# Layer norms of a two-layer encoder step: mean summed into all partitions, reciprocal kept as columns and spread from a repeated column

## The chip, the cores and the metric

One core of one Trainium2 chip runs the whole kernel in one launch. TensorE does the matrix products, VectorE (DVE) and ScalarE (ACT) the elementwise work, GpSimd (POOL) a part of it, SyncE starts the DMAs. The metric is the device time of the launch in microseconds. Lower is better.

## What is computed

A two-layer encoder step on 640 tokens (512 of a prompt, 8 x 16 of samples) with 1024 features, all in float32. Each layer is a half feed-forward block, a mixer (attention over a band in layer 0, attention over selected keys in layer 1), and a second half feed-forward block. After each of these six stages comes a layer norm; the change is about these six alone.

```python
def layer_norm(x, g, b):
    mu = jnp.mean(x, axis=-1, keepdims=True)
    var = jnp.mean(jnp.square(x - mu), axis=-1, keepdims=True)
    return (x - mu) * lax.rsqrt(var + 1e-5) * g + b

def half_ffn_block(x, wg, wu, wd, g, b):
    return layer_norm(ALPHA * x + 0.5 * swiglu(x, wg, wu, wd), g, b)

# for each of 2 layers, with D_MODEL 1024 and D_FF 2816
x = half_ffn_block(x, ...)                 # norm 0, norm 3
x = layer_norm(ALPHA * x + mixer(x), ...)  # norm 1, norm 4
x = half_ffn_block(x, ...)                 # norm 2, norm 5
```

## The kernel before

**Layout.** The activations `xres` stay in SBUF transposed: 128 features on the partitions, KD = 8 blocks of features d = 0 to 7, T = 640 tokens along the free dimension. A mean over features is therefore a sum over the 128 partitions and over the eight blocks. Products run at float32 accuracy as three reduced-precision products of a high and a low part: ACT copies the high part (`wh`, `whx`, `xh`, `xbh`; helper `high`, line 888, and `split_high`, line 849), DVE or POOL subtracts it to get the low part (`wl`, `wlx`, `xl`, `xbl`; `low`, line 1204, and lines 708, 724, 731).

**Order.** Each engine has its own program, written out by hand in one order, and waits on semaphores. There is no scheduler: what stands behind a waiting instruction on its engine waits too. `ffn` runs a feed-forward block with seven products in place of eight per pair of tiles, for which DVE first forms sums of weight quarters (`sums`, lines 1194 to 1199). `down` runs the output projection of a mixer.

**Ahead of a norm.** In the last eight output steps d = 0 to 7 before a norm, TensorE finishes block d, DVE adds it to the residual (`xres`, line 1282 in a feed-forward block, 1159 in a projection), adds the block into `zsum` (1289 or 1164), ACT squares it into `sq` (948 or 859) and DVE adds the square into `qsum` (1292 or 1167). Both sums are zeroed before d = 0. Block 7 isn't added into `zsum`; TensorE takes it by itself.

**The norm.** `statistics` on TensorE takes column sums (line 1745): five groups of 128 tokens as stationary operand against a column `ones` of 1/1024, for `zsum`, then for block 7 (the mean), then for `qsum` (the mean square). The results are columns: 128 tokens on the partitions, 5 columns. DVE copies the mean (1308), squares it (1310), lays it on diagonals (`on_diagonals`, 1302: identity times the column, 128 x 640), later forms the variance (1317); ACT takes the root (972), DVE the reciprocal (1319) and lays that on diagonals too. TensorE spreads each of the two over all partitions by a product with `one`, a 128 x 128 tile of ones (line 1759, four instructions each time two passes: 512 and 128 tokens). DVE then centres block k (1328) and scales block k (1335) in turn, and ACT applies gain and bias twice (978 or 980 into the high part for the next product, 981 into `xres`). Norms 1, 2 and 4 are followed by a feed-forward block (`split` set), norms 0 and 3 by projections, norm 5 by the output.

**Weights of the next stage.** Seven operands q = 0 to 6 of the following feed-forward block are prepared around a norm: before norms 1 and 4 (`between` in `down`), DVE makes the low parts 0 to 2 right before the residual add of block 7; the low parts 3 to 6 are made inside `norm`, two behind the first diagonals and two behind the second. Before norm 2 it is the same, with `sums` at d = 3 and 4. ACT copies the high parts 3 to 6 behind its square of block 7, ahead of the root, for which it loads another function table.

The names `big` and `ps` in the profile are the scratch tile that holds `zsum`, `qsum`, the diagonals and `sq`, and the PSUM.

## Time and profile before

| what | us |
|---|---|
| median of 3 runs | 2751.98 |
| lowest and highest of them | 2751.28, 2756.24 |
| the profiled execution | 2754.45 |
| its span, first to last instruction | 2752.7 |

The time outside the span is 1.75 us. The mean granted TensorE clock over the span is 0.966 of full speed. The busiest engine is PE with 2586.0 us (94%), then DVE with 1745.7 us (63%), ACT with 1184.1 us (43%) and POOL with 359.7 us (13%). The page's chain of work that ended last goes back from the last instruction to what released each piece; its share by engine tells whose work sets the end. PEclk in a row is the clock that TensorE was granted: 1.00 is 2.4 GHz, 0.50 is 1.2 GHz. PE is the product part of TensorE, PEld the loading of its stationary operand. A float32 product shows as two records for one instruction.

### The profile page before, as it was taken

Reading aid. Unit: us, or ns where it says so; the run is one execution under the profiler, and the core shown is the slowest. Engines: PE = TensorE matmul, PEld = TensorE weight load, DVE = VectorE, ACT = ScalarE, POOL = GpSimd, SP = SyncE. Lnnn points to the kernel's source line nnn. Section 1 sums busy time; section 2 is a strip of 40 time slices with the busy share of each in tenths; the row PEclk is TensorE's granted clock in tenths of the full one; section 3 lists DMA queues with packets and bytes.
Section 4 is the critical chain, followed back from the end, with each engine's and each line's share of the span. In section 5 each row is a group of like instructions: output and inputs, shape, how many; then the busy total and the mean of one; then the engine's idle time right before and its main releaser. Section 6 shows DMA issues by size and latency. Waiting matters only on the chain.

```text
span 2752.7 us, 47292 instructions
## 1 busy us (share of the span) xinstructions
PE 2586.0 (94%) x17816; PEld 2423.4 (88%) x17816; DVE 1745.7 (63%) x3061; ACT 1184.1 (43%) x2273; POOL 359.7 (13%) x406
## 2 busy tenths in 40 slices
PE   6999999998888899999989999999987998999998
PEld 6999998997557799999979999987874697999997
DVE  6766667112656876666787666673855577766666
ACT  5444444323542554444465444443254525444444
POOL 4000000433312200000010000012246221000000
PEclk9999999999999899999989999999999998999998
DMA  2323322233393122222213222222130621222222
GB/s 93 107 96 111 106 82 62 71 113 110 114 314 129 58 81 85 77 90 80 77 31 97 73 85 85 82 57 49 51 93 13 152 61 62 93 62 77 85 77 62
DMA packets 260480, 241.05 MB, mean 88 GB/s; under 512 B 13777, under 2 KB 235201, under 8 KB 260289
## 3 DMA queue, kind: packets, MB, share of 16 engines
q1 hardware_dynamic: 260288, 238.47, 28.1%
q8 instruction: 123, 2.02, 0.3%
q14 instruction: 69, 0.56, 0.1%
HBM read 223.46 MB, written 14.98 MB: 87 GB/s over the span
## 4 chain that ended last, share of the span: by engine, by line
PE 81%; issue 5%; DVE 4%; ACT 4%; POOL 3%; DMA 2%; SPq 0%; DVEq 0%; POOLq 0%; ACTq 0%
PE ps L1695 37%; PE ps L1706 21%; PE ps L1626 12%; PE ps L1636 1%; PE ps L1795 1%; DMA raw<-in_ffn_w_up 1%; PE ps L1808 1%; PE ps L1785 1%; PE ps L1852 1%; POOL xbl L731 1%; PE ps L1838 1%; PE ps L1868 1%; PE ps L1759 1%; PE ps L1889 1%; ACT wh L888 1%
## 5 line engine op out<-in xcount | busy, mean ns | idle before, releaser
L1695 PE MATMUL ps<-xbh,wh 128*128 128x320 f32 x1392 | 432.5, 311 | 21.5 <-issue 21.5
L1695 PE MATMUL ps<-xbl,wh 128*128 128x320 f32 x1392 | 431.8, 310 | 0.0
L1695 PE MATMUL ps<-xbh,wl 128*128 128x320 f32 x1392 | 431.2, 310 | 0.0
L1695 PE MATMUL ps<-xbl,whx 128*128 128x320 f32 x1008 | 311.7, 309 | 0.0
L1695 PE MATMUL ps<-xbh,whx 128*128 128x320 f32 x1008 | 311.6, 309 | 0.0
L1695 PE MATMUL ps<-xbh,wlx 128*128 128x320 f32 x1008 | 311.5, 309 | 0.0
L1282 DVE SCALAR_TENSOR_TENSOR xres<-xres,ps 128x640 f32<-128x640 f32 x192 | 157.5, 820 | 233.6 <-PE ps L1706 233.6
L708 POOL TENSOR_TENSOR wl<-raw,wh 128x1024 fp32r<-128x1024 f32 x56 | 141.1, 2521 | 1162.2 <-ACT wh L849 1162.2
L1695 PEld LDWEIGHTS ps<-xbh,wh 128*128 128x128 f32 x1392 | 264.5, 190 | 22.5 <-issue 22.5
L1695 PEld LDWEIGHTS ps<-xbl,wh 128*128 128x128 f32 x1392 | 264.3, 190 | 0.0
L1695 PEld LDWEIGHTS ps<-xbh,wl 128*128 128x128 f32 x1392 | 264.1, 190 | 0.0
L888 ACT ACTIVATE wh<-s_buf 128x512 fp32r<-128x512 f32 x224 | 140.5, 627 | 171.5 <-PE ps L1706 139.7
L888 ACT ACTIVATE whx<-raw 128x512 fp32r<-128x512 f32 (+1 forms) x228 | 139.3, 613 | 165.4 <-PE ps L1706 86.3
L1204 DVE TENSOR_TENSOR wl<-raw,wh 128x512 fp32r<-128x512 f32 (+1 forms) x228 | 153.6, 674 | 86.8 <-ACT wh L888 76.1
L888 ACT ACTIVATE wh<-raw 128x512 fp32r<-128x512 f32 (+1 forms) x228 | 139.6, 614 | 149.7 <-PE ps L1706 101.9
L1204 DVE TENSOR_TENSOR wlx<-raw,whx 128x512 fp32r<-128x512 f32 (+1 forms) x228 | 154.1, 679 | 75.5 <-ACT whx L888 74.2
L1706 PE MATMUL ps<-hh,wh 128*128 128x320 f32 x800 | 183.8, 310 | 13.1 <-DVE xres L1282 7.4
L1695 PEld LDWEIGHTS ps<-xbh,wlx 128*128 128x128 f32 x1008 | 189.6, 188 | 0.0
L1695 PEld LDWEIGHTS ps<-xbl,whx 128*128 128x128 f32 x1008 | 189.2, 188 | 0.0
L1695 PEld LDWEIGHTS ps<-xbh,whx 128*128 128x128 f32 x1008 | 189.2, 188 | 0.0
L1626 PE MATMUL ps<-xh,wh 128*128 128x320 f32 x800 | 183.0, 310 | 2.5 <-POOL wl L708 2.0
L1706 PE MATMUL ps<-hl,wh 128*128 128x320 f32 x800 | 183.0, 309 | 0.0
(296 smaller groups left out, 5616.3 us busy)
## 6 DMA issues: line engine op xcount, KB each, us to landing
raw<-in_ffn_w_gate SPq DMA_DIRECT2D x44, 1024.0 KB, 5.4
raw<-in_ffn_w_up SPq DMA_DIRECT2D x44, 1024.0 KB, 5.4
raw<-in_ffn_w_down SPq DMA_DIRECT2D x80, 512.0 KB, 3.5
a_kc<-in_cache_a_k SPq DMA_DIRECT2D x16, 1024.0 KB, 5.4
a_vc<-in_cache_a_v SPq DMA_DIRECT2D x16, 1024.0 KB, 5.2
raw<-in_a_w_in SPq DMA_DIRECT2D x24, 512.0 KB, 3.8
raw<-in_b_w_in SPq DMA_DIRECT2D x16, 512.0 KB, 3.8
skewed<-tab SPq DMA_DIRECT2D x16, 328.0 KB, 6.0
```

Of the source, the lines that this page charges most:

```text
L708: nc.gpsimd.tensor_tensor(wl[s][:, 0:kt, :], raw[s][:, 0:kt, :], wh[s][:, 0:kt, :].bitcast(F32), ALU.subtract).then_inc(w_lo[s], 1)
L731: nc.gpsimd.tensor_tensor(x_block(xbl, k), x_res(k), x_block(xbh, k).bitcast(F32), ALU.subtract).then_inc(xl_ready, 1)
L888: nc.scalar.activation(high_of(q)[:, 0:tiles_of(q), :], weights_of(q), ACT.Copy).then_inc(f_hi, 1)
L1204: nc.vector.tensor_tensor(low_of(q)[:, 0:k, :], weights_of(q), high_of(q)[:, 0:k, :].bitcast(F32), ALU.subtract).then_inc(f_lo, 1)
L1282: nc.vector.scalar_tensor_tensor(out=two(z), in0=two(z), scalar=ALPHA if g == 0 else 1.0, in1=ps[:, b:b + 2, 0:TH], op0=ALU.mult, op1=ALU. ...
L1626: mm = nc.tensor.matmul(ps[:, 2 * s + c, 0:TH], w[:, k, :], x[:, k, TH * c:TH * (c + 1)], start=k == 0 and j == 0, stop=k == kt - 1 and j ...
L1636: mm = nc.tensor.matmul(ps[:, 2 * s + c, 0:TH], w[:, k, :], x[:, k, TH * c:TH * (c + 1)], start=k == 0 and w is wh[s] and x is xh, stop=la ...
L1695: mm = nc.tensor.matmul(ps[:, bank, 0:TH], w[:, k, :], xb[:, x, k, :], start=starts and k == 0 and i == 0, stop=k == KH - 1 and i == 2, sk ...
L1706: mm = nc.tensor.matmul(ps[:, b + c, 0:TH], w[:, k, :], x[:, k, TH * c:TH * (c + 1)], start=k == 0 and i == 0, stop=k == tiles - 1 and i == 2)
L1759: mm = nc.tensor.matmul(spread_ps[i][:, lo:hi], one[:], diag[:, i, lo:hi], start=True, stop=True)
L1785: nc.tensor.matmul(ps[:, 2 * (u % 2) + r, 0:P * (qt + 1)], mix["qT"][rows, t, P * qt:P * (qt + 1)], keys, start=True, stop=True).then_inc( ...
L1795: mm = nc.tensor.transpose(ps[:, 4 + r, P * k:P * (k + 1)], prob_buf(m, u, r)[:, P * k:P * (k + 1)], ident[:])
```

## The change

In words:

- `one` now holds 1/1024, and the mean is summed straight into all partitions: TensorE multiplies `one` with `zsum` (640 tokens) and then with block 7 (640 tokens) into one PSUM region. The first diagonals are gone.
- The columns are still taken, for the variance: `zsum`, `qsum`, block 7, and now the square of block 7 by itself, so that DVE adds neither block 7 nor its square. The sums start from blocks 0 and 1 without zeroing.
- The reciprocal stays a column. TensorE spreads it with the column repeated 128 times as stationary operand against the identity, five products of 128 tokens. The second diagonals are gone.
- DVE centres three blocks before it waits for the spread reciprocal, and stays three ahead.
- A tiny root on `ready` after the square of block 6 makes ACT load the root's table there.
- High and low parts of the next weights move: five low parts (0 to 4) are made before the residual add of block 7, two (5 and 6) behind it. For norm 2 the `sums` move to d = 1 and 2.
- The loops of `down` on DVE and ACT are written out.

The core of the diff:

```diff
+    NSUM = KD - 2
-            nc.gpsimd.memset(one[:], 1.0).then_inc(s_const, 1)
+            nc.gpsimd.memset(one[:], 1.0 / D).then_inc(s_const, 1)
...
+            def square_of(n, d, norm):
+                act.wait_ge(out_taken[d % 2], n + 2)
+                if d >= 2:
+                    act.wait_ge(qsum_done, NSUM * norm + max(d - 2, 1))
+                nc.scalar.activation(sq[:, d % 2, :], xres[:, d, :], ACT.Square).then_inc(sq_done, 1)
+                if d == KD - 2:
+                    load_root()
+            def load_root():
+                nc.scalar.activation(ready[:], eps[:], ACT.Sqrt)
             def down(base, norm, f):
+                for i in range(DOWN):
+                    for s in range(2):
+                        d = 2 * i + s
+                        if i < DOWN - 1:
+                            split_high(s, base + i + 1, KD)
+                        elif s == 0:
+                            high(f, 0)
+                        else:
+                            for q in range(1, 5):
+                                high(f, q)
+                        square_of(base + i, d, norm)
+                for q in range(5, RING):
                     high(f, q)
...
             def to_ffn(f):
                 def finish(d):
+                    for q in {3: (0,), 4: (1,), 5: (2,), 6: (3, 4), 7: (5, 6)}.get(d, ()):
+                        high(f, q)
...
+            def add_stats(L, d, taken, count):
+                if d < KD - 1:
+                    dve.wait_ge(taken, count)
+                    if d:
+                        if d > 1:
+                            dve.wait_ge(zsum_done, NSUM * L + d - 1)
+                        nc.vector.tensor_tensor(zsum, xres[:, 0, :] if d == 1 else zsum, xres[:, d, :],
+                                                ALU.add).then_inc(zsum_done, 1)
+                        dve.wait_ge(sq_done, L * KD + d + 1)
+                        if d > 1:
+                            dve.wait_ge(qsum_done, NSUM * L + d - 1)
+                        nc.vector.tensor_tensor(qsum, sq[:, 0, :] if d == 1 else qsum, sq[:, d % 2, :],
+                                                ALU.add).then_inc(qsum_done, 1)
             def down(base, norm, f):
...
+                        if i == DOWN - 1:
+                            sums(f, s, 0)
+                            if s:
+                                for q in range(5):
+                                    low(f, q)
...
             def norm(L, last=False, split=None):
+                def centre(k):
+                    nc.vector.tensor_tensor(xres[:, k, :], xres[:, k, :], spread_ps[0], ALU.subtract).then_inc(centred, 1)
                 if split:
                     low(split, 5)
                     low(split, 6)
+                dve.wait_ge(cols_done, 2 * L + 1)
+                nc.vector.tensor_copy(mean_c[:], ps[:, 7, 0:TT]).then_inc(mc_done, 1)
...
+                nc.vector.reciprocal(rstd[:], std[:]).then_inc(rstd_done, 1)
+                dve.wait_ge(mean_done, L + 1)
+                for k in range(3):
+                    centre(k)
+                dve.wait_ge(spread, L + 1)
+                for k in range(KD):
+                    if k + 3 < KD:
+                        centre(k + 3)
+                    dve.wait_ge(centred, L * KD + k + 1)
+                    if k >= 2:
+                        dve.wait_ge(x_ready, (L + 1) * KD + k - 1)
+                    nc.vector.tensor_tensor(sq[:, k % 2, :], xres[:, k, :], spread_ps[1], ALU.mult).then_inc(scaled, 1)
...
             def statistics(L, taken, count):
+                def sums(i, of, first):
+                    for lo, hi in ((0, 512), (512, T)):
+                        mm = nc.tensor.matmul(spread_ps[i][:, lo:hi], one[:], of[:, lo:hi], start=first, stop=not first)
+                    return mm
+                pe.wait_ge(zsum_done, NSUM * (L + 1))
+                columns(7, zsum, True)
+                pe.wait_ge(qsum_done, NSUM * (L + 1))
+                columns(6, qsum, True)
                 pe.wait_ge(taken, count)
+                columns(7, xres[:, KD - 1, :], False).then_inc(cols_done, 1)
+                pe.wait_ge(sq_done, KD * (L + 1))
+                columns(6, sq[:, 1, :], False).then_inc(cols_done, 1)
+                sums(0, zsum, True)
+                sums(0, xres[:, KD - 1, :], False).then_inc(mean_done, 1)
+                pe.wait_ge(rstd_done, L + 1)
+                for j in range(TT):
+                    mm = nc.tensor.matmul(spread_ps[1][:, P * j:P * (j + 1)], rstd[:, j:j + 1].to_broadcast([P, P]), ident[:],
+                                          start=True, stop=True)
+                mm.then_inc(spread, 1)
```

How the instructions stand. First TensorE at norm 1, between the last product of the projection and the first of the feed-forward block; `ones,big` are column sums of `zsum` or `qsum` or a square, `big,one` a spreading. Before:

```order
L1745 MATMUL ps<-ones,big 128x1 x5
L1745 MATMUL ps<-ones,xres 128x1 x5
L1745 MATMUL ps<-ones,big 128x1 x5
L1759 MATMUL ps<-big,one 128x512
L1759 MATMUL ps<-big,one 128x128
L1759 MATMUL ps<-big,one 128x512
L1759 MATMUL ps<-big,one 128x128
L1686 MATMUL ps<-xbh,whx 128x320
```

And now:

```order
L1731 MATMUL ps<-ones,big 128x1 x10
L1731 MATMUL ps<-ones,xres 128x1 x5
L1731 MATMUL ps<-ones,big 128x1 x5
L1727 MATMUL ps<-big,one 128x512
L1727 MATMUL ps<-big,one 128x128
L1727 MATMUL ps<-xres,one 128x512
L1727 MATMUL ps<-xres,one 128x128
L1747 MATMUL ps<-ident,rstd 128x128 x5
L1668 MATMUL ps<-xbh,whx 128x320
```

Fifteen column products became twenty, and where two spreadings stood there are now two sums of the mean's parts and behind them the spreading of the reciprocal.

Second DVE at the same norm, from the low parts ahead of the residual add of block 7 on. Before:

```order
L1204 TENSOR_TENSOR wlx<-raw,whx 128x512 x3
L1159 SCALAR_TENSOR_TENSOR xres<-xres,ps 128x640
L1167 TENSOR_TENSOR big<-big 128x640
L1308 COPY mean<-ps 128x5
L1310 TENSOR_TENSOR mean<-mean 128x5
L1302 TENSOR_TENSOR big<-ident,mean 128x640
L1204 TENSOR_TENSOR wl<-raw,wh 128x512
L1204 TENSOR_TENSOR wl<-s_buf,wh 128x512
L1317 TENSOR_TENSOR var<-ps,mean 128x5
L1319 RECIPROCAL rstd<-std 128x5
L1302 TENSOR_TENSOR big<-ident,rstd 128x640
```

And now:

```order
L1203 TENSOR_TENSOR wlx<-raw,whx 128x512 x3
L1203 TENSOR_TENSOR wl<-raw,wh 128x512
L1203 TENSOR_TENSOR wl<-s_buf,wh 128x512
L1180 SCALAR_TENSOR_TENSOR xres<-xres,ps 128x640
L1203 TENSOR_TENSOR wl<-su_buf,wh 128x512
L1203 TENSOR_TENSOR wl<-s_buf,wh 128x512
L1300 COPY mean_c<-ps 128x5
L1302 TENSOR_TENSOR m<-mean_c 128x5
L1305 TENSOR_TENSOR var<-ps,m 128x5
L1307 RECIPROCAL rstd<-std 128x5
L1294 TENSOR_TENSOR xres<-xres,ps 128x640 x4
L1318 TENSOR_TENSOR big<-xres,ps 128x640
```

Two low parts moved ahead of the residual add (line 1159 before, 1180 now), the last `qsum` add and both diagonals are gone, and four centrings stand ahead of the first scaling (line 1335 before, 1318 now).

## Rows read from the trace of the kernel before

**Rows 1.** The page: share of the span by engine, and the chain that ended last
```profile
PE 2586.0 (94%) x17816; PEld 2423.4 (88%) x17816; DVE 1745.7 (63%) x3061; ACT 1184.1 (43%) x2273; POOL 359.7 (13%) x406
...
PE 81%; issue 5%; DVE 4%; ACT 4%; POOL 3%; DMA 2%; SPq 0%; DVEq 0%; POOLq 0%; ACTq 0%
```

**Rows 2.** Windows, the six norms: stretch, us, busy by engine, granted clock, DMA
```profile
466.80:477.48 10.68, 8.25 (x40) 5.71 (x38) 7.45 (x11) 3.27 (x4) 4.07 (x2) 0.69 0.34 98
917.61:926.84 9.23, 8.58 (x40) 5.84 (x38) 7.67 (x15) 4.40 (x7) 0.00 (x0) 0.70 0.00 1
1377.92:1389.33 11.41, 9.11 (x40) 6.68 (x38) 9.75 (x19) 4.40 (x7) 0.00 (x0) 0.70 0.00 0
1838.78:1849.46 10.68, 8.26 (x40) 5.73 (x38) 7.44 (x10) 3.27 (x4) 4.06 (x2) 0.70 0.38 98
2265.80:2275.03 9.23, 8.50 (x40) 5.76 (x38) 7.77 (x16) 4.40 (x7) 0.00 (x0) 0.71 0.00 1
2725.48:2733.86 8.38, 7.46 (x40) 5.27 (x38) 5.27 (x10) 2.32 (x3) 0.00 (x0) 0.79 0.00 0
```

**Rows 3.** Timeline, PE, norm 0: start, us, engine, line, operation, [idle <- releaser]
```profile
466.80 1.17 PE L1745 MATMUL ps<-ones,big 128*128 128x1 f32 x10
467.87 1.28 PE L1745 MATMUL ps<-ones,xres 128*128 128x1 f32 x10
469.55 1.27 PE L1745 MATMUL ps<-ones,big 128*128 128x1 f32 x10 [0.40 <-DVE big L1292]
472.74 4.63 PE L1759 MATMUL ps<-big,one 128*128 128x512 f32 x8 [1.91 <-DVE big L1302]
```

**Rows 4.** Timeline, DVE, norm 0: the first centrings and the first scaling
```profile
475.27 1.55 DVE L1328 TENSOR_TENSOR xres<-xres,ps 128x640 f32<-128x640 f32 x2 [1.10 <-PE ps L1759]
477.48 0.82 DVE L1335 TENSOR_TENSOR big<-xres,ps 128x640 f32<-128x640 f32 x1 [0.65 <-PE ps L1759]
```

**Rows 5.** Line 1302, the diagonals: count, shortest, median and longest ns, first, last
```profile
L1302 DVE TENSOR_TENSOR big<-ident,mean x6: 820/821/3001, 469.7 to 2728.4; 128x640 f32<-128x640 f32 x6
```

**Rows 6.** Windows, parts of norms 0 and 1 at one granted clock
```profile
470.80:477.48 6.68, 4.66 (x9) 2.26 (x8) 4.53 (x7) 0.38 (x2) 1.20 (x1) 0.50 0.44 129
917.61:921.30 3.69, 3.34 (x31) 3.25 (x29) 2.74 (x7) 2.63 (x5) 0.00 (x0) 1.00 0.01 2
921.40:926.84 5.44, 5.14 (x10) 2.48 (x9) 4.83 (x9) 1.67 (x3) 0.00 (x0) 0.50 0.00 0
```

**Rows 7.** Timeline, DVE, around the last residual add of norm 1
```profile
915.81 1.89 DVE L1204 TENSOR_TENSOR wlx<-raw,whx 128x512 fp32r<-128x512 f32 x3
917.81 0.82 DVE L1159 SCALAR_TENSOR_TENSOR xres<-xres,ps 128x640 f32<-128x640 f32 x1
```

**Rows 8.** Timeline, ACT, norm 1: square, last weight copy, table load, root
```profile
918.67 0.74 ACT L859 ACTIVATE big<-xres 128x640 f32<-128x640 f32 x1 [4.36 <-DVE xres L1159]
...
920.87 0.61 ACT L888 ACTIVATE wh<-s_buf 128x512 fp32r<-128x512 f32 x1
921.50 1.28 ACT L972 ACT_TABLE_LOAD   x1
922.79 0.30 ACT L972 ACTIVATE std<-var,eps 128x5 f32<-128x5 f32 x1
```

**Rows 9.** Timeline, DVE, around the last residual add of norm 2
```profile
1378.20 1.89 DVE L1204 TENSOR_TENSOR wlx<-raw,whx 128x512 fp32r<-128x512 f32 x3
1380.01 0.81 DVE L1282 SCALAR_TENSOR_TENSOR xres<-xres,ps 128x640 f32<-128x640 f32 x1
```

**Rows 10.** Timeline, PE, norm 2: the first column sum
```profile
1377.92 1.17 PE L1745 MATMUL ps<-ones,big 128*128 128x1 f32 x10
```

**Rows 11.** Timeline, PE, norm 5: a spreading at full clock, a group of transposes
```profile
2729.37 1.47 PE L1759 MATMUL ps<-big,one 128*128 128x512 f32 x4
...
2742.02 2.80 PE L1979 MATMUL ps<-ident,xres 128*128 128x128 f32 x10 [0.61 <-ACT xres L981]
```

**Rows 12.** Timeline, PE, norm 1: where the products run on without a pause
```profile
943.38 0.42 PE L1690 MATMUL ps<-xbl,whx 128*128 128x320 f32 x1 [1.53 <-POOL xbl L731]
```

More of the change, by code:

```diff
@@ L1169, in clear_sums @@
-            def clear_sums():
-                nc.vector.memset(zsum, 0.0).then_inc(zsum_done, 1)
-                nc.vector.memset(qsum, 0.0).then_inc(qsum_done, 1)
-            def down(base, first, norm, f):
-                clear_sums()
-                with dve.Fori(0, DOWN - 1) as i:
-                    down_step(i + base, i, first, norm)
-                sums(f, 0, 0)
-                def between():
-                    sums(f, 1, 0)
-                    for q in range(3):
-                        low(f, q)
-                down_step(base + DOWN - 1, DOWN - 1, first, norm, final=True, between=between)
+            def add_stats(L, d, taken, count):
[11 more added lines that the diff above has]
+                                                ALU.add).then_inc(qsum_done, 1)
@@ new lines, in down @@
+            def down(base, norm, f):
+                for i in range(DOWN):
+                    for s in range(2):
+                        d, z = 2 * i + s, xres[:, 2 * i + s, :]
+                        if i == DOWN - 1:
[3 more added lines that the diff above has]
+                                    low(f, q)
+                        dve.wait_ge(mm_done[s], base + i + 2)
+                        nc.vector.scalar_tensor_tensor(out=two(z), in0=two(z), scalar=ALPHA, in1=out2(s),
+                                                       op0=ALU.mult, op1=ALU.add).then_inc(out_taken[s], 1)
+                        add_stats(norm, d, out_taken[s], base + i + 2)
@@ L1595, in _ @@
             attention(0)
-            down(a_out, True, 1, 1)
+            down(a_out, 1, 1)
             norm(1, split=1)
```

127 lines of the change are left out of this document (22 added, 105 removed).

## The prediction

> **What bounds the kernel now.** I read the page first: PE is busy 94% of the span and carries 81% of the chain that ended last [rows 1]. So a change that touches no large product can only matter where PE runs out of products. The six norms are such places: between its last product and the first one of the next stage PE does nothing but column sums and spreadings, and the next stage's first product needs a scaled block. I take as one norm the stretch from the first column sum to the first scaling on DVE. The windows give 10.68, 9.23, 11.41, 10.68, 9.23 and 8.38 us for norms 0 to 5, 59.61 us by addition, 2.2% of the span [rows 2]. That is all the change can win or lose, but for what it shifts by its moved weights.
>
> Does a shift of the first scaling shift the end one for one? Behind it ACT and POOL work through eight blocks, and PE takes them as they come. In norm 1 the first scaling is at 926.84 (the end of that stretch) and PE runs on without a pause from 943.38, behind a wait for POOL [rows 2, 12], 16.54 us later. That chain (eight blocks on ACT, then POOL) is not edited, and DVE only feeds it. I take one for one.
>
> Then the timelines of one norm. In norm 0, column sums of one operand take 1.07 us (466.80 to 467.87); three such groups run with a pause each, then PE waits 1.91 us for the diagonals and spreads twice in 4.63 us [rows 3]. DVE began centring at 475.27 and scaled at 477.48, each right behind a spreading; the longest of the six mean diagonals took 3001 ns, the median one 821 [rows 3 to 5]. The windows also show the clock: 1.00 for the column sums, 0.50 from 470.80 on in norm 0 and from 921.40 on in norm 1 [rows 6].
>
> **The change part by part.** I write S for the time at which the new sums of the mean can start, counted from the first column sum.
>
> *Column sums.* There are now four groups, all ahead of the sums of the mean. Two of them (`zsum`, `qsum`) need nothing of block 7, but in norm 0 the old first group started only when the last product was through, so the second one pushes block 7 behind it. S = 4 x 1.07 = 4.28 us if no operand is late. The square of block 7 isn't: ACT's square takes 0.74 us, beside a group of 1.07 [rows 8].
>
> *Sums of the mean.* Two times 640 tokens against `one`, the same shapes as line 1759 had: 4.63 us at half clock [rows 3]. At full clock one spreading took 1.47 us, of which the start of the next need not wait for the tail; I take 2.4 for both [rows 11]. Before, only one such piece stood ahead of the centring; the second is the price of leaving out the diagonals.
>
> *Spreading the reciprocal.* A repeated column as stationary operand isn't in the trace. Below it is bounded by a group of column sums, five loads with one-token products, 1.07 us; above by five transposes of 128 x 128, 2.80 us at half clock [rows 3, 11]. It has five loads and 128 tokens each, as the transposes: I take 2.80 at half clock and 1.4 at full. The reciprocal is ready by then: copy, square, variance, root and reciprocal are all small and run beside the sums of the mean. In norms 0 and 3 the little square reads two SBUF operands while POOL subtracts, and may be held as the diagonals of 3001 ns were against 821; such a wait, 2.2 us, still ends under the 4.63 us [rows 5].
>
> *First scaling.* Behind the spreading one centring (0.73 us from one to the next: two took 1.55 with 0.82 for the last) [rows 4] still precedes it. At half clock it comes at S + 4.63 + 2.80 + 0.73 = S + 8.16. At full clock DVE is last: S + 2.4 + four centrings of 0.73 = S + 5.3.
>
> *What moves.* In norms 1 and 4 DVE came out of three low parts of 1.89 us at 917.7 and started the residual add at 917.81 without idling [rows 7]. Two more ahead of it are 2 x 0.63 = 1.26 us, on the path: I put the add at 918.95, and block 7's columns at 919.80, behind its 0.82 us. S becomes 4.33, hardly more than 4.28, since the two free groups of column sums fill 2.14 us. So this delay is nearly covered; if the columns were cheaper it would cost 1.2. The two low parts left behind the add hide under the sums. In norm 2 the add came at 1380.01 behind three low parts that began at 1378.20, when the products had ended at 1377.92 [rows 9, 10]: DVE was late. With `sums` two steps earlier it catches up, but the low parts 3 and 4 now need high parts that ACT makes behind the moved table load. The add lies between 1378.1 (products) and 1380.0 (as before); I take 1379.0, which gives block 7's columns at 1379.9 and S = 4.1. In norms 0, 3 and 5 nothing is moved ahead of the add.
>
> *Table load.* It takes 1.28 us, and in norm 1 the root was held up by it, since it stood behind four copies, the last of them at 920.87 [rows 8]. Now it is gone from there; but the root no longer ends last, so this wins nothing. The load starts 0.02 us after the copy before it ends and the root follows it at once [rows 8]. The Trainium skill ("ScalarE: Activation LUTs", What ACT_TABLE_LOAD costs) adds about 1.38 us of drain to each switch of sets; the trace shows none around this load. By the page the moved load would make norm 2 about 1.4 us later than I say.
>
> *Gone at no gain.* Twelve zeroings, the adds of d = 0 and of the last square: DVE waits for PE in those steps, or nobody waits for it. The last `qsum` add did stand ahead of the third column group, and is paid back by the square's own group.
>
> **The sum.** With the clock at half from S on, a norm lasts S + 8.16. Norms 0 and 3: 12.44 against 10.68, +1.76 each. Norms 1 and 4: 12.49 against 9.23, +3.26 each. Norm 2: 12.26 against 11.41, +0.85. Norm 5: 12.44 against 8.38, +4.06. Together +14.95 us. The half clock need not last all the way: the half stretch of norm 0 was 6.68 us within the window [rows 6], and PE is now busy without a break, so I let it end after some 6.7 us, at about S + 6.6. That leaves 0.8 us of the spreading at full clock, 0.4 us saved in each norm: 6 x 0.4 = 2.4. In some executions it will end later or earlier. **Forecast: +12 us.** The profiled execution took 2754.45 with a span of 2752.7, 1.75 outside; the same with the change would be 2766.5. The median of the three runs is 2751.98, and I hang the forecast on it: **2764.0 us**, 0.4% slower.
>
> **The rivals.**
>
> *The clock stays up.* If PE's unbroken work keeps the clock at full through the norm, each lasts S + 5.3: 9.6 in norms 0, 1, 3, 4 and 5, 9.4 in norm 2. That is -1.1, +0.4, -2.0, -1.1, +0.4 and +1.2, together -2.2 us: **2749.8**, no slower than before. It decides when the clock does not fall before the sums of the mean. Against it: in norm 1 PE was busy 3.34 of 3.69 us with column sums, the clock 1.00, and right behind it the clock was 0.50 [rows 6]; the new kernel has one group of columns more there, not fewer. A variant in which it falls but returns after half of the dense work ends near 2758. The Trainium skill ("TensorE: Matmul & The Clock Gate", Why this matters for your kernels) says that drops in mid-kernel are avoided by leaving PE no long idle gap between bursts of products. By this rule the clock stays up, and the sum is this rival's; the row above speaks against it, since there was no such gap in norm 1 either.
>
> *The gain is real and larger.* DVE loses its diagonals, 3.0 us once and 0.8 us at the median, and two table loads leave the path. If the columns of `zsum` and `qsum` turned out hidden beside the last products, S would fall by 2.1 us in norms 0, 3 and 5; with a full clock that makes -2.2 - 6.4 = -8.6: **2743**. Against it: in norm 0 the group for `zsum` could not start before the last product though `zsum` was ready; PE takes them in order.
>
> *Dearer than I say.* The spreading by a repeated column takes more than the transposes, or the small square waits for POOL longer, or the residual add of norms 1 and 2 comes later behind the low parts: 1 us more per norm, **2770**.
>
> *It doesn't do what it says:* the instruction order shows that both diagonals are gone and all counts as described; I give this nothing.
>
> **How the numbers follow.** Forecast (2759 to 2768) 0.60; the clock returns early, near 2758, 0.12; clock stays up, 2750, 0.13; large gain, 2743, 0.07; dearer, 2770, 0.08. A measurement of this kernel can tell about 0.2% from no change, 5.5 us. Slower by more than that (above 2757.5): 0.60 + 0.08 and half of the second, 0.74. Same: the other half and the third, 0.19. Faster: 0.07. For eight in ten I leave out the large gain and the upper part of the dear case: 2749 to 2769.
>
> **What would show it.** In the profile after: four groups of column sums of 1.07 us in a row, sums of the mean of about 4.6 us at clock 0.50, the repeated column near 2.8 us (this is the least known price), four centrings right behind the sums, and first scalings 12 us after the first column sum. The residual add of norm 1 should stand 1.1 us later against the last product, that of norm 2 nearer to it. Wrong would be: clock 1.00 beside the sums of the mean, PE idle between its pieces for DVE, or PE running on less than 16.5 us behind the first scaling in norm 1.

## The result and the profile after

| | before | after |
|---|---|---|
| median, us | 2752.11 (4 runs) | 2768.77 (4 runs) |
| lowest and highest | 2751.28, 2756.24 | 2766.85, 2771.50 |
| profiled execution, span | 2754.45, 2752.7 | 2768.32, 2766.6 |
| six norms, first column sum to first scaling | 59.61 | 78.91 |
| rest of the span | 2693.1 | 2687.7 |

The kernel is slower by 16.7 us: a ratio of 1.0062, 95% interval 1.0049 to 1.0074. The forecast was +12 us and 2764.0, its range ended at 2769. The profiled executions differ by 13.9 us, since that of before lay 2.3 above its median.

The page of the kernel after, the lines that answer to [rows 1]:

```profile
PE 2609.0 (94%) x17936; PEld 2447.6 (88%) x17936; DVE 1713.7 (62%) x3019; ACT 1183.3 (43%) x2279; POOL 356.5 (13%) x406
...
PE 41%; issue 3%; POOL 2%; ACT 2%; DVE 1%; DMA 1%; POOLq 0%; SPq 0%; DVEq 0%; ACTq 0%
```

PE works 23 us more, DVE 32 us less. The gain on DVE is real and lies beside PE's work. The shares of the chain can't be compared with those of [rows 1], since they add up to 50% only, and I read nothing from them.

The windows of the six norms, to be laid beside [rows 2] (stretch, us, busy time and count of PE, PEld, DVE, ACT, POOL, then granted clock, DMA share, GB/s):

```profile
465.84:478.93 13.09, 11.23 (x60) 8.97 (x58) 5.97 (x10) 2.77 (x4) 4.66 (x2) 0.74 0.28 80
917.17:930.23 13.06, 11.21 (x60) 9.33 (x58) 6.74 (x13) 2.08 (x4) 0.00 (x0) 0.74 0.00 1
1380.43:1395.50 15.07, 13.02 (x60) 10.67 (x58) 6.85 (x13) 3.70 (x8) 0.00 (x0) 0.66 0.00 1
1844.36:1857.07 12.71, 11.23 (x60) 8.97 (x58) 6.18 (x10) 2.77 (x4) 4.66 (x2) 0.73 0.31 83
2274.03:2286.36 12.33, 11.22 (x60) 8.97 (x58) 6.74 (x14) 2.07 (x4) 0.00 (x0) 0.72 0.01 2
2735.18:2747.83 12.65, 11.23 (x60) 8.97 (x58) 4.44 (x9) 1.04 (x2) 0.00 (x0) 0.73 0.00 1
```

Against before they are longer by 2.41, 3.83, 3.66, 2.03, 3.10 and 4.27 us, 19.3 in all. In all six the last piece of PE ends 1.1 to 1.8 us behind the start of the first centring, while DVE reaches the first scaling 2.93 us behind it: DVE ends the norm.

Norm 0 on PE (compare [rows 3]) and on DVE (compare [rows 4]); timeline, columns start, us, engine, line, operation, [idle <- releaser]:

```profile
465.84 2.29 PE L1731 MATMUL ps<-ones,big 128*128 128x1 f32 x20
467.99 1.41 PE L1731 MATMUL ps<-ones,xres 128*128 128x1 f32 x10
469.26 2.27 PE L1731 MATMUL ps<-ones,big 128*128 128x1 f32 x10
471.39 2.48 PE L1727 MATMUL ps<-big,one 128*128 128x512 f32 x4
473.67 2.29 PE L1727 MATMUL ps<-xres,one 128*128 128x512 f32 x4
475.79 1.28 PE L1747 MATMUL ps<-ident,rstd 128*128 128x128 f32 x10
```

```profile
469.50 0.17 DVE L1300 COPY mean_c<-ps 128x5 f32<-128x5 f32 x1 [2.65 <-PE ps L1731]
469.70 1.70 DVE L1302 TENSOR_TENSOR m<-mean_c 128x5 f32<-128x5 f32 x1
...
475.99 3.02 DVE L1294 TENSOR_TENSOR xres<-xres,ps 128x640 f32<-128x640 f32 x4 [3.63 <-PE ps L1727]
478.93 0.81 DVE L1318 TENSOR_TENSOR big<-xres,ps 128x640 f32<-128x640 f32 x1
```

The two groups at 465.84 take 2.15 us together, the third 1.27, the fourth 2.13. Nothing is waited for between the pieces of PE. The spreading from the repeated column takes 1.28 us here, and is through at 477.07, while DVE is centring until 478.93. The windows give the clock of two norms (compare [rows 6]):

```profile
465.84:468.94 3.10, 3.10 (x31) 3.10 (x29) 0.82 (x1) 2.47 (x3) 2.23 (x1) 1.00 0.00 0
468.94:475.74 6.80, 6.80 (x21) 4.73 (x21) 2.22 (x4) 0.30 (x1) 2.43 (x2) 0.50 0.54 154
917.17:919.47 2.30, 2.30 (x24) 2.30 (x22) 1.92 (x3) 0.35 (x1) 0.00 (x0) 1.00 0.00 0
919.47:926.27 6.80, 6.80 (x25) 5.53 (x26) 1.89 (x6) 1.73 (x4) 0.00 (x0) 0.50 0.00 1
```

In the six norms the clock fell 3.1, 2.3, 3.3, 3.6, 4.0 and 3.6 us behind the first column sum. PE had been busy every moment since the last product, except for 0.94 us in norm 2. The half stretch, the time until the clock is back at 1.00, lasted 6.8 us in five norms and 10.2 in norm 2.

Norm 2 on DVE, then on ACT, then on PE, to be laid beside [rows 9, 10]:

```profile
1381.58 0.69 DVE L1203 TENSOR_TENSOR wl<-raw,wh 128x512 fp32r<-128x512 f32 x1 [1.21 <-ACT wh L891]
...
1382.79 0.82 DVE L1279 SCALAR_TENSOR_TENSOR xres<-xres,ps 128x640 f32<-128x640 f32 x1
```

```profile
1378.77 0.74 ACT L952 ACTIVATE big<-xres 128x640 f32<-128x640 f32 x1 [2.36 <-issue]
1379.53 1.28 ACT L858 ACT_TABLE_LOAD   x1
1380.82 0.20 ACT L858 ACTIVATE ready<-eps 128x1 f32<-128x1 f32 x1
1380.93 0.61 ACT L891 ACTIVATE wh<-raw 128x512 fp32r<-128x512 f32 x1
```

```profile
1383.66 2.27 PE L1731 MATMUL ps<-ones,xres 128*128 128x1 f32 x10 [0.94 <-DVE xres L1279]
```

The residual add stands 2.36 us behind the first column sum (before 2.09): DVE's low part 3 waited 1.21 us for a high part that ACT made behind the moved table load.

### The profile page after: what moved, and what is told of

Same layout as the page of the kernel before. It is cut to its first block, busy times and chain, and to the rows that moved or that the text cites. A ratio compares the mean times of both kernels' runs of the same rounds, so it can differ in the third digit from the quotient of the medians.

```text
span 2766.6 us, 47388 instructions
## 1 busy us (share of the span) xinstructions
PE 2609.0 (94%) x17936; PEld 2447.6 (88%) x17936; DVE 1713.7 (62%) x3019; ACT 1183.3 (43%) x2279; POOL 356.5 (13%) x406
## 3 DMA queue, kind: packets, MB, share of 16 engines
q8 instruction: 124, 2.03, 0.3%
## 4 chain that ended last, share of the span: by engine, by line
PE 41%; issue 3%; POOL 2%; ACT 2%; DVE 1%; DMA 1%; POOLq 0%; SPq 0%; DVEq 0%; ACTq 0%
PE ps L1677 19%; PE ps L1688 10%; PE ps L1608 6%; PE ps L1618 1%; PE ps L1731 1%; PE ps L1727 1%; PE ps L1878 1%; PE ps L1784 1%; POOL big L766 0%; DVE xres L1294 0%; PE ps L1884 0%; POOL xbl L728 0%; DMA raw<-in_ffn_w_up 0%; ACT xres L983 0%; PE ps L1797 0%
## 5 line engine op out<-in xcount | busy, mean ns | idle before, releaser
L1608 PE MATMUL ps<-xh,wl 128*128 128x320 f32 x800 | 182.1, 309 | 0.0
```

What stands on the lines that cost most here:

```text
L1608: mm = nc.tensor.matmul(ps[:, 2 * s + c, 0:TH], w[:, k, :], x[:, k, TH * c:TH * (c + 1)], start=k == 0 and j == 0, stop=k == kt - 1 and j ...
```

## Experiments

All are ratios to the kernel before, run beside each on the same chip, whose medians were 2749.59 to 2750.82 us, and 2752.11 for after. A difference of two ratios is turned into us with 2750.

| kernel | median, us | ratio, 95% interval | six norms, us |
|---|---|---|---|
| after | 2768.77 | 1.0062, 1.0049 to 1.0074 | 78.91 |
| e1 two centrings ahead | 2758.35 | 1.0030, 1.0020 to 1.0040 | 67.34 |
| e2 mean first | 2765.59 | 1.0055, 1.0043 to 1.0068 | 77.4 |
| e3 weights back | 2766.82 | 1.0053, 1.0040 to 1.0065 | 74.69 |
| e5 extra group | 2774.55 | 1.0089, 1.0075 to 1.0104 | 86.65 |
| e8 wide columns | 2758.85 | 1.0033, 1.0020 to 1.0046 | 59.23 |
| e10 root late | 2767.20 | 1.0056, 1.0041 to 1.0072 | 77.57 |
| e4 before, repeated column | 2748.12 | 0.9991, 0.9982 to 1.0000 | 58.19 |
| e6 e4, mean by sums | 2751.14 | 1.0008, 0.9999 to 1.0017 | 65.51 |
| e7 both by repeated columns | 2742.58 | 0.9976, 0.9967 to 0.9984 | 54.42 |
| e9 e7, sums of weights earlier | 2743.02 | 0.9972, 0.9963 to 0.9981 | 54.01 |

The last column is of one profiled execution each, and holds what the clock did in that one. For e2 it is counted from its first sum of the mean, which stands 1.08 us ahead of the first column sum.

**e1: two centrings ahead instead of four.**

```diff
-                for k in range(3):
-                    centre(k)
+                centre(0)
+                centre(1)
                 dve.wait_ge(spread, L + 1)
                 for k in range(KD):
-                    if k + 3 < KD:
-                        centre(k + 3)
+                    if 0 < k < KD - 1:
+                        centre(k + 1)
```

> The changed kernel with one edit: DVE centres blocks 0 and 1 ahead of the first scaling, not blocks 0 to 3, and then alternates as the kernel before did. Theory A: in the changed kernel the first scaling follows four centrings (2.94 us behind the sums of the mean), though the reciprocal is spread 1.1 to 1.9 us behind those sums. So the first scaling comes 1.1 to 1.5 us earlier in each norm and the time falls by 8 us, from 2768.8 to about 2761. Theory B: the centring ahead is free, since ACT sets the pace of the blocks; then the time stays at 2768 to 2769.

Norm 0 of this kernel, DVE:

```profile
476.23 1.55 DVE L1294 TENSOR_TENSOR xres<-xres,ps 128x640 f32<-128x640 f32 x2 [3.67 <-PE ps L1727]
477.70 0.81 DVE L1318 TENSOR_TENSOR big<-xres,ps 128x640 f32<-128x640 f32 x1
```

From the first centring to the first scaling it is 1.47 us in place of 2.93, in all six norms, 8.8 us together. The ratio fell by 0.0032, 8.8 us. DVE doesn't wait for the spreading even so. This is half of the change's loss: the two extra centrings were the end of the path, and they buy nothing. Behind the first scaling of norm 0 ACT runs its sixteen instructions without a pause in both kernels, 1.63 us a block, where DVE needs 1.46. (The norms of this execution are 11.6 us shorter in all; the other 2.8 go with its clock, which was at half for 3.4 us only in norms 1 and 4.)

**e2: sums of the mean ahead of the columns.** PE sums `zsum` into all partitions, takes the columns of `zsum` and `qsum`, sums block 7, then takes its columns; DVE centres three blocks before it copies the mean.

```diff
                 pe.wait_ge(zsum_done, NSUM * (L + 1))
+                sums(0, zsum, True)
                 columns(7, zsum, True)
...
                 pe.wait_ge(taken, count)
+                sums(0, xres[:, KD - 1, :], False).then_inc(mean_done, 1)
                 columns(7, xres[:, KD - 1, :], False).then_inc(cols_done, 1)
                 pe.wait_ge(sq_done, KD * (L + 1))
                 columns(6, sq[:, 1, :], False).then_inc(cols_done, 1)
-                sums(0, zsum, True)
-                sums(0, xres[:, KD - 1, :], False).then_inc(mean_done, 1)
```

> The changed kernel with its pieces on TensorE reordered: the sum of zsum stands ahead of all column groups, that of block 7 ahead of block 7's columns, and DVE centres three blocks before it reads the columns. The work is the same. Theory A: what counts is the length of the column groups and sums in a row, mostly at half clock; the first sum now runs at full clock (1.2 us less), and the spreading, no longer the centring, ends last (up to 0.9 us less): 1 to 2 us less per norm, 2757 to 2763. Theory C: the order of sums and columns is what costs, since the centring could start with the sums; then 3 us less per norm, 2751. Theory D: the clock alone; if the early dense work keeps it at full, each norm loses 4 us or more, under 2745.

```profile
466.80 1.24 PE L1727 MATMUL ps<-big,one 128*128 128x512 f32 x4
467.88 2.29 PE L1731 MATMUL ps<-ones,big 128*128 128x1 f32 x20
470.03 2.02 PE L1727 MATMUL ps<-xres,one 128*128 128x512 f32 x4
471.84 2.13 PE L1731 MATMUL ps<-ones,xres 128*128 128x1 f32 x10
473.83 2.27 PE L1731 MATMUL ps<-ones,big 128*128 128x1 f32 x10
476.99 2.50 PE L1747 MATMUL ps<-ident,rstd 128*128 128x128 f32 x10 [0.88 <-DVE rstd L1310]
```

```profile
470.79:485.00 14.21, 10.51 (x42) 9.24 (x42) 8.36 (x15) 4.19 (x6) 3.48 (x3) 0.50 0.26 74
```

The first sum of the mean ran at full clock in 1.08 us, and the centrings were hidden as meant. But now two groups of columns ran at half clock (1.99 us from 471.84 to 473.83), the reciprocal came late (0.88 us of waiting), the spreading took 2.50 us, and the half stretch lasted 17.1 us in five norms and 20.5 in one, against the 6.8 and 10.2 of after. Of the 6 to 12 us that the first theory gave, 2 came (ratio 0.0007 lower, less than the noise). The order of the pieces moves the slow clock from one to another, it does not take it away.

**e3: the preparation of weights as before.** High and low parts and the sums of weights stand where the kernel before has them, the rest is after.

```diff
-                                for q in range(5):
+                                for q in range(3):
                                     low(f, q)
...
-                        if f == 1 and d in (1, 2):
-                            sums(f + 1, d - 1, 0)
+                        if f == 1 and d in (3, 4):
+                            sums(f + 1, d - 3, 0)
```

> The changed kernel with the preparation of the next weights back where the kernel before has it (three low parts ahead of the residual add of block 7, four behind; high parts and the sums of weight quarters likewise), the early table load kept. Theory A: in norms 1 and 4 the two column groups that need nothing of block 7 cover the later residual add, so nothing is won there; norm 2 wins 0.3 us: 2767 to 2769. Theory E: the moved weights cost 1.2 us in each of norms 1 and 4 and 2 to 3 us in norm 2, since the residual add waits for high parts behind the table load: 2763 to 2765.

The residual adds of norms 1 and 4 went back to +0.20 us, that of norm 2 to +2.07. Norms 1, 4 and 5 lasted as long as in after (13.01, 12.55 and 13.09 against 13.06, 12.33 and 12.65), so the moved low parts are covered by the free groups of columns, as the prediction had it: in norms 1 and 4 of after the third group starts 2.15 us behind the first, at once behind the second, as it does in norm 0. Its norms 0 and 2 were shorter (11.44 and 12.25 against 13.09 and 15.07); there the half stretch lasted 3.4 us only in this execution. The time lies 2.5 us below after by the ratio, inside both intervals: whether the moved weights cost anything isn't settled by it.

**e10: the root's table loaded at the root again.**

```diff
-                if d == KD - 2:
-                    load_root()
```

> The changed kernel without the tiny root behind the square of block 6, so that ScalarE loads the root's table at the root itself, as in the kernel before. Theory A (in norm 2 the load of 1.28 us in front of the copies of high parts 3 and 4 is what made VectorE's low part 3 wait 1.21 us and the residual add come at +2.36 us): the add comes at +1.1 to +1.3 in norm 2, its first scaling 0.9 to 1.3 us earlier (13.8 to 14.2 in place of 15.07), and in the other norms the root, now 1.28 us later, still ends ahead of the centrings, which end last: first scalings unchanged within 0.2, the sum 77.7 to 78.1 in place of 78.91, the time 1 us less, not to be told from the changed kernel by time. Theory B (VectorE is late in norm 2 by its own work): the add stays at +2.2 to +2.4. Theory C (the root becomes last): first scalings of norms 0, 1, 3, 4 and 5 0.3 us or more later and the kernel 2 us or more slower.

Norm 2, DVE and ACT:

```profile
1379.50 0.68 DVE L1199 TENSOR_TENSOR wl<-raw,wh 128x512 fp32r<-128x512 f32 x1
...
1380.70 0.82 DVE L1275 SCALAR_TENSOR_TENSOR xres<-xres,ps 128x640 f32<-128x640 f32 x1
```

```profile
1383.39 1.28 ACT L970 ACT_TABLE_LOAD   x1
1385.09 0.30 ACT L970 ACTIVATE std<-var,eps 128x5 f32<-128x5 f32 x1 [0.41 <-DVE var L1301]
```

The low part no longer waits, the add comes at +1.06 us in place of +2.36, norm 2 lasts 12.58 in place of 15.07. The load ends before the variance is there, so the root loses nothing. That norm is shorter by more than the 1.3 us of the add, for in this execution its clock was also at half for 6.8 us in place of 10.2. In the other norms the centrings end last with or without the early load, so it won nothing there. The time can't be told from after's.

**e5: one more group of columns**, on `qsum` into a place of the PSUM that nobody reads.

```diff
                 columns(6, qsum, True)
+                for j in range(TT):
+                    nc.tensor.matmul(ps[:, 5, 256 + j:257 + j], qsum[:, P * j:P * (j + 1)], ones[:, 0:1], start=j == 0, stop=j == TT - 1)
```

> The changed kernel with one column group more in each norm (qsum once more, into a PSUM place that nobody reads), the doubled cost. Its output is that of the changed kernel. If a group costs what the forecast took for it, 1.07 us, the six add 6.4 us: 2775 (on a chip where the kernel before takes 2751, 2773). Theory G: the column groups push TensorE over to half clock, and what stands behind them pays it; the added group then costs 2.1 us or more in most norms, 11 to 13 us: 2778 to 2781. In norms 1, 2 and 4, where block 7 comes late, up to 1 us of it may be covered.

```profile
468.96 1.25 PE L1740 MATMUL ps<-ones,big 128*128 128x1 f32 x10
```

The added group is this line: it runs at full clock, 1.11 us up to the next. The six norms grew by 7.74 us, 1.29 a group, the ratio by 0.0027 (7.4 us). That is near the price of a group at full clock (1.1 us). Theory G, with 11 to 13 us, missed. The groups at the end did run at half clock (2.13 us), but the half stretch kept its length, 6.8 us in five norms and 10.2 in norm 2 as in after, so that what came behind it ran at full clock again.

**e4: before, with the reciprocal alone spread from a repeated column.**

```diff
-                dve.wait_ge(rstd_done, L + 1)
-                on_diagonals(1, rstd)
...
+                pe.wait_ge(rstd_done, L + 1)
+                for j in range(TT):
+                    mm = nc.tensor.matmul(spread_ps[1][:, P * j:P * (j + 1)], rstd[:, j:j + 1].to_broadcast([P, P]), ident[:],
+                                          start=True, stop=True)
```

> The kernel before with one part of the change alone: the reciprocal is spread from a repeated column against the identity, five products, and its diagonals are gone; the mean is laid on diagonals as before. Theory A: the repeated column costs 2.1 us at half clock in place of 2.5 and 0.8 us of DVE go: 0.3 us less in norms 0, 2 and 3, 0.8 in norms 1 and 4, 0.9 in norm 5, 3 us in all: 2749. Theory F: the repeated column is part of what made the changed kernel slower; then the time rises by 3 us or more, to 2755 or above.

This part of the change costs nothing and may win a little: 58.19 us of norms against 59.61, and a ratio just below 1, whose interval reaches 1.0000.

**e6: e4, with the mean summed into all partitions.** The first diagonals go, and `zsum` and block 7 are multiplied with `one` of 1/1024, as in after; columns, weights and the pace of centring stay those of before.

```diff
-                on_diagonals(0, mean)
...
-                for lo, hi in ((0, 512), (512, T)):
-                    mm = nc.tensor.matmul(spread_ps[0][:, lo:hi], one[:], diag[:, 0, lo:hi], start=True, stop=True)
+                for of in (zsum, xres[:, KD - 1, :]):
+                    for lo, hi in ((0, 512), (512, T)):
+                        mm = nc.tensor.matmul(spread_ps[0][:, lo:hi], one[:], of[:, lo:hi], start=of is zsum, stop=of is not zsum)
```

> The kernel before with the reciprocal spread by a repeated column (the kernel of an earlier run, 2748) and one part of the change added: the mean is summed into all partitions from zsum and block 7 in place of its diagonals. Column groups stay three, blocks are centred and scaled in turn. Theory A: two sums of 4.6 us at half clock replace 0.8 us on DVE and one spreading of 2.5; centring starts 8.6 us after the first column sum, the first scaling at 10.7 in norms 0, 1, 3, 4 and 5 and 13.5 in norm 2. That is nothing in norms 0 and 3, where the diagonals waited for POOL, and 2 to 2.6 us in each other: 9 us more, 2757. Theory H: the sums of the mean aren't the loss (the groups of columns and the centring ahead are all of it): 2748 to 2750.

```profile
474.51 1.55 DVE L1325 TENSOR_TENSOR xres<-xres,ps 128x640 f32<-128x640 f32 x2 [3.69 <-PE ps L1753]
476.12 0.82 DVE L1332 TENSOR_TENSOR big<-xres,ps 128x640 f32<-128x640 f32 x1
```

The norms grew by 7.3 us against e4, the ratio by 0.0017 (4.7 us), less than the 9 us expected. Summing the mean costs more than its diagonals did: a second piece of 2.1 us on PE at half clock, in place of a wait for them. In norms 0 and 3, where the mean's diagonals took 3.0 us beside POOL [rows 5], the two cost the same (10.85 against 10.69 us); in the other four, where they took 0.82, the sums are dearer by 1.4 to 2.7 us, the 2.7 with a half stretch of 6.8 us against 3.4.

**e7: before, both statistics spread from repeated columns.** No diagonals, and no sums of the mean either.

```diff
-                on_diagonals(0, mean)
...
+                pe.wait_ge(mean_copied, L + 1)
+                for j in range(TT):
+                    mm = nc.tensor.matmul(spread_ps[0][:, P * j:P * (j + 1)], mean[:, j:j + 1].to_broadcast([P, P]), ident[:],
+                                          start=True, stop=True)
+                mm.then_inc(spread, 1)
```

> The kernel before with both statistics spread by a repeated column: the mean's column is copied from PSUM and used like the reciprocal's, and all diagonals are gone. Theory A: 0.8 us of diagonals (3.0 in norms 0 and 3) leave the path and each spreading takes 2.1 us at half clock in place of 2.5; the first scaling comes 8.3 us after the first column sum in norms 0, 1, 3 and 4, 8.0 in norm 5, 10.7 in norm 2: 52 us for the six against 59.6, so 2743, faster than both kernels. Rival: TensorE was the limit in the other norms already and only norms 0 and 3 gain, 2746; or the clock eats it, 2748 and above.

Norm 0, PE and DVE:

```profile
470.04 2.48 PE L1753 MATMUL ps<-ident,mean 128*128 128x128 f32 x10
472.32 2.34 PE L1758 MATMUL ps<-ident,rstd 128*128 128x128 f32 x10
```

```profile
472.56 1.55 DVE L1325 TENSOR_TENSOR xres<-xres,ps 128x640 f32<-128x640 f32 x2 [1.55 <-PE ps L1753]
474.76 0.82 DVE L1332 TENSOR_TENSOR big<-xres,ps 128x640 f32<-128x640 f32 x1 [0.65 <-PE ps L1758]
```

The mean's spreading starts right behind the third group of columns, where before PE waited 1.91 us for the diagonals [rows 3]; the mean's column is copied while PE takes the group for `qsum`. Norm 0 lasts 9.36 us, all six 54.42. This kernel beats both: 2742.58 us against 2749.59 of before on its chip, 7 us by the medians and 0.24% by the ratio, with the interval clear of 1 and the time as expected. Against e6 it is the price of summing the mean once more: 11.1 us of norms, 8.6 us of time.

**e9: e7, with the sums of weights at blocks 1 and 2 before norm 2.**

```diff
-                        if f == 1 and d in (3, 4):
-                            sums(f + 1, d - 3, 0)
+                        if f == 1 and d in (1, 2):
+                            sums(f + 1, d - 1, 0)
```

> The best variant so far (both statistics spread by a repeated column) with one edit: before norm 2 the two sums of weight quarters stand at blocks 1 and 2, as in the changed kernel, and no longer at 3 and 4. Its norm 2 lasted 11.04 us, 1.5 to 2.9 more than the others, with the residual add of block 7 at 2.08 us behind the first column sum. Theory A (VectorE is still behind at that add because its sums of weights stand too late): the add comes at 0.2 to 1.2, norm 2 lasts 9.2 to 10.2, the kernel 1 to 2 us less than 2742.6, 2740.5 to 2741.5, ratio 0.997. Theory B (VectorE is behind in every one of the last steps, whatever stands where, or the three low parts at block 6 alone make the delay): the add stays at 1.8 to 2.1, norm 2 at 11.0, the time at 2742.6.

```profile
1371.68 0.82 DVE L1282 SCALAR_TENSOR_TENSOR xres<-xres,ps 128x640 f32<-128x640 f32 x1 [0.95 <-PE ps L1703]
...
1375.90 0.81 DVE L1282 SCALAR_TENSOR_TENSOR xres<-xres,ps 128x640 f32<-128x640 f32 x1
```

DVE had caught up (it waited for PE at 1371.68), the add came at +0.90 in place of +2.08 us, norm 2 lasted 9.89 in place of 11.04. This bears out the prediction's step on the earlier `sums`; in after it was lost again to the table load. No gain of 1 us can be seen in the time.

**e8: e1, with column products 32 tokens wide.** Each column product takes 32 equal columns of `one` as moving operand, and DVE reads every 32nd result.

```diff
-                        mm = nc.tensor.matmul(ps[:, bank, j:j + 1], of[:, P * j:P * (j + 1)], ones[:, 0:1],
+                        mm = nc.tensor.matmul(ps[:, bank, 32 * j:32 * (j + 1)], of[:, P * j:P * (j + 1)], one[:, 0:32],
```

> The kernel with two centrings ahead (2758) and its column groups made denser: each product streams 32 equal columns, not one, and DVE reads every 32nd. The result is the same. A group should take 1.3 us at full clock in place of 1.07. Theory G with the density of the work as what keeps the clock: it stays at 1.00 through the groups, the sums take 2.3 us in place of 4.6 and the first scaling comes 9 us after the first column sum: 2746 to 2750. Rival: the clock falls as before and the groups only get longer, 2760 to 2766.

Norms 0 and 3 of the profiled execution:

```profile
465.35:473.64 8.29, 7.90 (x60) 6.75 (x58) 4.63 (x7) 2.77 (x4) 4.66 (x2) 1.00 0.39 108
1830.23:1841.85 11.62, 11.23 (x60) 8.97 (x58) 4.39 (x7) 2.77 (x4) 4.66 (x2) 0.71 0.35 91
```

The same 60 records take 8.29 us where the clock stays up and 11.62 where it falls: that is the whole price of a half stretch of 6.8 us in a norm, 3.3 us. A wide group costs no more than a narrow one (1.12 us against 1.11). In this execution the clock kept up through norms 0 and 5 and fell in or behind the columns of the others; it was also the fastest of five, 2750.01 us. The median, 2758.85, is e1's. So the width may help to hold the clock in some norms of some executions, and five runs don't show that it does.

## Why the prediction was right or wrong

The direction was right, and so was the view that the norms set it. The size was 4.7 us short, at the end of the range. Two steps failed: "Column sums", which had the clock fall behind all groups, and "First scaling", which had the wrong work end last and came near its number by luck. In the six norms alone the sum said +12.55 us, and the trace shows +19.30; the rest of the span, forecast to stay, was 5.4 us shorter in the profiled execution, which hides most of the miss.

**"Column sums" failed.** S, the time from the first column sum to the sums of the mean, was put at 4.28, 4.33 and 4.1 us: four groups at full clock. It was 5.55, 6.25, 7.49, 5.12, 4.75 and 5.07 us, 8.6 more in all. The rows had the clock fall 3.7 to 4.9 us behind the first column sum in before, where the groups were through at 4.0; I took this for a fall behind the columns, from one execution. In e4, whose groups are those of before, it comes 2.2 to 4.4 us behind the first column sum, in after 2.3 to 4.0. So a fourth group stands where the clock is already at half, and often a part of the third too. Some 7.4 of the 8.6 us are of this kind. The other 1.3 is the late add in norm 2: with it and the full clock S would have been 3.23 + 2 x 1.07 = 5.37 there, 1.27 above the 4.1.

**"What moves"** was right for norms 1 and 4: the add of norm 1 came at +1.10 us behind the first column sum (before +0.20), forecast +1.34, and the free groups cover it (e3). For norm 2 the add was put at 1.1 us behind the first column sum and came at 2.36. The condition was written there, the high parts behind the moved table load, but its price wasn't worked out: the square of 0.74, the load of 1.28 and two high parts of 0.6 us each. e10 gives the add at +1.06 without the load. The load itself cost no more than its 1.28 us: it ends at 1380.81, and ACT's next instruction starts at 1380.82.

**"Sums of the mean"**: 4.4 us from 471.39 to 475.79 in norm 0, for 4.63. The half clock as foreseen; in norm 1 the clock was back before their end, 3.68 us. The 6.7 us that I gave the half stretch came true in five norms, but the rows didn't carry it: the window of norm 0 ended with the norm, and in norm 1 of before the clock stayed at half for 17.1 us, far past the first scaling (window of before, columns as in [rows 2]):

```profile
921.35:938.40 17.05, 13.34 (x36) 9.11 (x36) 15.87 (x24) 12.41 (x17) 6.39 (x6) 0.50 0.00 0
```

**"Spreading the reciprocal"**: 1.28 us at full clock (bounds 1.07 and 1.4) and 2.06 in the slowest norm of after (forecast 2.80). The term that I called the least known was put too high at half clock.

**"First scaling"**: by S + 7.76 with the saving, measured S + 7.45 at the mean. The size came out by another path. The forecast had the spreading last and one centring behind it; in the trace the four centrings ended last, 2.93 us behind the sums, and the spreading ended 1.1 to 1.8 us behind their start. I had the two paths, S + 4.63 + 2.80 + 0.73 and S + 4.63 + 4 x 0.73 = S + 7.55, and worked out the second only for the full clock. With the spreading below 2.2 us it is the second that counts. e1 shows it: two centrings fewer, 8.8 us less.

**The little square** took 1.70 and 1.91 us in norms 0 and 3 beside POOL, 0.17 in the others, and delayed nothing, as foreseen. The Trainium skill ("SBUF — State Buffer", SBUF: two separate sides) has a DVE instruction with two SBUF inputs and a GpSimd one that reads SBUF hold a shared port pair one at a time. These rows agree: in both norms the square ended 0.03 us behind POOL's subtraction.

**"One for one"**: PE restarts at 946.75 in norm 1, 16.52 us behind the first scaling, for 16.54 [rows 12]:

```profile
946.75 0.61 PE L1672 MATMUL ps<-xbl,whx 128*128 128x320 f32 x1 [1.53 <-POOL xbl L728]
```

The rest of the span was nevertheless 5.4 us shorter than before. Five of the seven stretches between the norms lost 0.6 to 1.9 us each, and the mixer between norms 3 and 4 gained 0.6; why isn't shown. Over all kernels the rest ran from 2683 to 2693 us, and there the largest part is the same mixer, from first scaling to first column sum: 412.9 us in e7, 416.3 in before, 417.0 in after, 421.4 in e3. Its instructions are the same but for the adds and weight parts of its last steps. Some 50 us behind the scaling the clock falls in every kernel, for 10.2 us in e7, 13.7 in before and 20.5 in after; a second stretch near 350 us lasts 3.4, 13.7 and 6.8 us. After and e7:

```profile
1909.50:1929.50 20.00, 19.07 (x48) 9.75 (x50) 7.51 (x21) 4.46 (x11) 0.03 (x1) 0.50 0.19 46
1895.50:1905.30 9.80, 9.33 (x26) 4.58 (x25) 3.68 (x10) 2.64 (x6) 0.00 (x0) 0.50 0.31 81
```

e3 has a long stretch at both places (20.5 and 13.7) and the longest stage. So the lengths fit. Whether a kernel has its long stretch in every execution isn't known, since each was profiled once. A difference of 1.5 us needs no edit: ahead of norm 0 before, e4, e6, e7 and e9 run the same instructions but for a constant, and need 466.8, 466.4, 465.3, 465.4 and 465.9 us. With this stays open why medians differ by up to 4 us from what the norms say (e6: 4.7 for 7.3; e3 to after; e9 to e7).

**The rivals.** The clock did not stay up: the rule of the Trainium skill ("TensorE: Matmul & The Clock Gate", Why this matters for your kernels), that no long idle gap means no drop, would have given 2749.8. The trace speaks against it for this kind of work: PE has no gap in norm 0, and the clock falls. The price of that rival was right: norm 0 of e8, at full clock throughout, took 8.29 us with two centrings, which makes 9.75 with four, for 9.6. The large gain didn't come. The time is near that of the dear case, 2770, of whose three reasons one came, the late add, and in norm 2 alone.

**The sum after the fact**, in ratios: the repeated column for the reciprocal -0.0009 (e4), the mean by sums instead of diagonals +0.0017 (e6), the fourth group, the moved weights and the moved table load together +0.0022 (from e6 to e1), two more centrings ahead of the first scaling +0.0032 (from e1 to after). One part costs nothing or helps, three cost; a difference is uncertain by 0.0009 in the first, 0.0013 in the two in the middle and 0.0016 in the last. The third is the least understood. A group more did cost 7.4 us in e5, but the norms of the two profiled executions differ by 1.8 us only (65.51, 67.34) where the times differ by 6, since the fourth group takes the place of an add on DVE and of PE's wait for it (0.40 us in norm 0), and the half stretches of e1 are shorter in norms 1 and 4. Of what is left, 4.0 us lie in the mixer between norms 3 and 4 (417.0 us in e1, 413.0 in e6), where the clock was at half for 20.5 us in e1 and 10.2 in e6. So these 4 us may be no price of the three parts at all.

## What to carry to other kernels

Count a stage's instructions at the clock that they will have when they run, and don't take the moment of its fall from one execution. In these norms a half stretch of 6.8 us had a price of its own, 3.3 us (e8), and a group more cost little beyond its 1.1 us at full clock (e5), as long as the stretch ended within the norm. Where a wait is covered by independent work, give it no more of that work than the wait is long; the work of which the first consumer needs only one piece should yield to that piece. A value needed in all partitions and already at hand as a column is spread cheaper by its repeated column than by summing again or by a diagonal.

## What the hardware showed that I had not expected

- TensorE's granted clock fell from 1.00 to 0.50 within work without a pause: column products (a 128 x 128 load and one token each) kept PE and PEld busy 3.10 of 3.10 us in norm 0 ahead of the fall, and 2.30 of 2.30 in norm 1. It fell 2.2 to 6.6 us behind the first piece in 70 of the 72 norms profiled here.
- A column repeated 128 times by a zero step can be the stationary operand, and is no dearer than an ordinary one: five such products of 128 tokens took 1.28 us at full clock and up to 2.50 at half, five transposes of the same shape 2.80 at half [rows 11].
- 32 tokens in place of one cost next to nothing in a column product: 1.12 us for a group against 1.11.
- How long the clock stays at half in a stage that no edit touches differs from one profile to another: some 50 us behind norm 3 it was 10.2 to 20.5 us, and the stage's length went with it, by some 4 us. Whether the edits ahead of it or the single execution make the difference was not tried.
